# A sparse-expert decoder block: the last expert's turn written out, with its second layer in column halves, and regions that end without GpSimd's drain

**Trace summary.** The page is one execution under the profiler, slowest core; times in us unless marked ns, Lnnn a source line. Parts: engine busy times, 40 slices in busy tenths (PEclk is TensorE's granted clock), DMA queues, the critical chain, the costliest instruction groups (busy, mean ns, idle before and its releaser), DMA issues.

```text
span 1584.9 us, 19998 instructions
## 1 busy us (share of the span) xinstructions
PE 1510.9 (95%) x6807; PEld 1196.5 (75%) x6808; DVE 1294.1 (82%) x1185; ACT 997.0 (63%) x886; POOL 244.0 (15%) x136
## 2 busy tenths in 40 slices
PE   7999988899689999999999999999999999999994
PEld 4478875458568888888888888888888888888883
DVE  2578045553779999999999999999999999999992
ACT  3524343431467777777776777777767777777771
POOL 0024350200270101010100011100000111111100
PEclk9999999999689999999999999999999999999997
DMA  7112222111799999999999999999999999999980
GB/s 265 54 53 102 78 100 83 53 63 58 260 336 358 380 378 379 362 364 370 374 381 383 388 371 367 365 372 375 377 385 377 364 368 370 371 380 374 385 334 13
DMA packets 99684, 458.42 MB, mean 289 GB/s; under 512 B 15750, under 2 KB 18458, under 8 KB 66794
## 3 DMA queue, kind: packets, MB, share of 16 engines
q1 hardware_dynamic: 89034, 439.13, 71.1%
q0 software_dynamic: 10624, 18.95, 5.0%
HBM read 452.34 MB, written 23.51 MB: 300 GB/s over the span
## 4 chain that ended last, share of the span: by engine, by line
PE 69%; DVE 1%; DMA 1%; issue 1%; ACT 0%; SPq 0%; POOL 0%; ACTq 0%; POOLq 0%
PE bank L1575 22%; PE bank L1577 22%; PE bank L1576 22%; PE bank L1556 3%; DMA ring<-in_w_exp 1%; PE bank L1563 1%; DVE wl L1444 1%; PE bank L1549 0%; ACT x_sb_r L1362 0%; DVE pick L1433 0%; DVE xl L1450 0%; DVE rows_sb_r L1444 0%; ACT y L1377 0%; ACT wh L1362 0%; POOL out_y L1238 0%
## 5 line engine op out<-in xcount | busy, mean ns | idle before, releaser
L1444 DVE TENSOR_TENSOR wl<-ring,wh 128x2048 fp32r<-128x2048 f32 x256 | 578.4, 2287 | 39.1 <-ACT wh L1362 38.5
L1362 ACT ACTIVATE wh<-ring 128x2048 fp32r<-128x2048 f32 x252 | 475.8, 1916 | 43.6 <-DMA ring<-in_w_exp 37.4
L1575 PE MATMUL bank<-wh,xh 128*128 128x512 f32 x752 | 297.7, 396 | 1.6 <-DVE xl L1450 1.6
L1577 PE MATMUL bank<-wh,xl 128*128 128x512 f32 x752 | 294.2, 391 | 0.0
L1576 PE MATMUL bank<-wl,xh 128*128 128x512 f32 x752 | 293.7, 391 | 0.0
L1444 DVE TENSOR_TENSOR rows_sb_r<-ring,x_sb_r 128x2048 fp32r<-128x2048 f32 x128 | 287.6, 2284 | 3.0 <-ACT x_sb_r L1362 2.6
L1362 ACT ACTIVATE x_sb_r<-ring 128x2048 fp32r<-128x2048 f32 x128 | 240.6, 1913 | 27.2 <-DMA ring<-in_w_exp 27.0
L1233 POOL DMA_INDIRECT xg<-xn_rows,slot_tab x30 | 62.5, 2084 | 765.1 <-PE bank L1556 765.1
L1575 PEld LDWEIGHTS bank<-wh,xh 128*128 128x128 f32 x752 | 141.7, 188 | 37.3 <-issue 8.9
L1577 PEld LDWEIGHTS bank<-wh,xl 128*128 128x128 f32 x752 | 141.8, 189 | 30.2
L1576 PEld LDWEIGHTS bank<-wl,xh 128*128 128x128 f32 x752 | 141.9, 189 | 28.7
(11 more groups left out here) (285 smaller groups left out, 2288.5 us busy)
## 6 DMA issues: line engine op xcount, KB each, us to landing
ring<-in_w_exp SPq DMA_DIRECT2D x384, 1024.0 KB, 9.3
ring<-in_w_in SPq DMA_DIRECT2D x6, 2048.0 KB, 8.2
x_sb<-in_x SPq DMA_DIRECT2D x8, 512.0 KB, 4.2
ring<-in_w_out SPq DMA_DIRECT2D x2, 2048.0 KB, 8.7
ring<-in_w_proj_a SPq DMA_DIRECT2D x1, 2048.0 KB, 7.5
ring<-in_w_proj_b SPq DMA_DIRECT2D x1, 2048.0 KB, 7.7
xn_rows<-rows_sb SPq DMA_DIRECT2D x4, 512.0 KB, 2.6
out_y<-x_sb SPq DMA_DIRECT2D x4, 512.0 KB, 13.1
```

Of the source, the lines that this page charges most:

```text
L1362: act.activation(high(w), ring[:, q, :], ACT.Copy).then_inc(wh_set, 1)
L1444: dve.tensor_tensor(low(w), ring[:, q, :], high(w).bitcast(F32), ALU.subtract).then_inc(wl_set, 1)
L1575: pe.matmul(bank, a_high, high(w)[:, cols], start=start, stop=False)
L1577: return pe.matmul(bank, a_low, high(w)[:, cols], start=False, stop=stop)
```

**Timings so far.**

| what | value |
|---|---|
| time, median of 3 runs (lowest to highest) | 1587.1 us (1585.65 to 1588.13) |
| the profiled execution: its time, its span | 1586.62 us, 1584.9 us |
| TensorE matmul, weight load: busy share | 95%, 75% |
| VectorE, ScalarE, GpSimd: busy share | 82%, 63%, 15% |
| chain that ended last: share of TensorE | 69% |
| last expert's scatter: start on GpSimd | 1570.41 us |
| the last two scatters: median from issue to landing | 6.4 us |

**Task.**

```python
xb = x_pad[tok]                                   # the tokens of one expert, in blocks of 128
hb = xb @ w_exp1[e] + b_exp1[e]
hg = jnp.minimum(hb[:, :D_EXPERT], SWIGLU_LIMIT)
hu = jnp.clip(hb[:, D_EXPERT:], -SWIGLU_LIMIT, SWIGLU_LIMIT)
act = (hu + 1.0) * (hg * jax.nn.sigmoid(SWIGLU_ALPHA * hg))
y = act @ w_exp2[e] + b_exp2[e]
return y * g[:, None].astype(y.dtype)             # then summed into each token's row, onto x
```

**Change tried.** The loop over experts ends one turn earlier, and its last turn is written out on ScalarE, VectorE and TensorE. In it no further tokens are gathered or transposed. The last expert's activations are transposed before the fourth unit of the previous expert's second layer, and are turned into the buffers `xh` and `xl`, ahead of the last units' splits. The second layer of the last expert is done by column halves: all products of columns 0 to 511 into one bank, then those of columns 512 to 1023 into another; each half is evicted and scattered by itself, into rows of half the width, whose indices VectorE computes. Apart from that, all regions are opened with `no_gpsimd_drain=True`, and GpSimd waits for its own last writes where it did not before.

```diff
-        block = ctx.enter_context(nc.Block())
+        block = ctx.enter_context(nc.Block(no_gpsimd_drain=True))
...
+        half_row = sb("half_row", [P, 2], U32)
+        y_last = [hg[:, 0:512], hg[:, 512:1024]]
...
+        def scatter_half(pool, n):
+            return pool.indirect_dma_start(out=out_rows.rearrange("s (h n) -> (s h) n", h=2),
+                                           out_offset=bass.IndirectOffsetOnAxis(ap=half_row[:, n:n + 1], axis=0),
+                                           in_=y_last[n], in_offset=None, bounds_check=2 * S - 1, oob_is_err=False,
+                                           compute_op=ALU.add)
...
-                if e + 2 <= NE:
+                if e + 2 < NE:
                     pool.wait_ge(xT_ready, e * 2 + 4)
                     gather(pool, token_column(e + 2)).then_inc(gathered, 16)
                 pool.wait_ge(y_set, e * 2)
                 scatter(pool, e - 1).then_inc(y_free, 16)
-            pool.wait_ge(y_set, 2 * NE)
-            scatter(pool, NE - 1).then_inc(y_free, 16)
...
+            pool.wait_ge(keys_then_half_rows, 6)
+            pool.wait_ge(y_free, 16 * NE)
+            for n in range(2):
+                pool.wait_ge(y_set, 2 * NE + n - 1)
+                scatter_half(pool, n).then_inc(y_free, 16)
...
-            with act.Fori(1, NE) as e:
+            with act.Fori(1, NE - 1) as e:
...
-            for half in range(2):
-                upper_half(ah, half, aT_ready, 2 * NE - 1 + half, ah_set)
-            act.wait_ge(unit_used, number(NE, 4))
-            act.wait_ge(y_free, 16 * NE)
-            gated_rows(NE - 1)
+
+            split_high(NE - 1, AHEAD)
...
+            sigmoid(NE - 1)
+            for i in range(KD + AHEAD, PER_E + AHEAD - 1):
+                split_high(NE - 1, i)
+            for half in range(2):
+                upper_half(xh, half, aT_ready, 2 * NE - 1 + half, ah_set)
+            split_high(NE - 1, PER_E + AHEAD - 1)
+            act.wait_ge(unit_used, number(NE - 1, PER_E))
+            act.wait_ge(y_free, 16 * (NE - 1))
+            gated_rows(NE - 2)
+            for n in range(2):
+                act.wait_ge(slots_then_y_ready, n + 4)
+                act.activation(y_last[n], banks[n][:, :], ACT.Copy, scale=slot_tab[:, NE - 1, 1:2]).then_inc(y_set, 1)
...
-            with dve.Fori(1, NE) as e:
+            with dve.Fori(1, NE - 1) as e:
...
-                lower_half(al, ah, half, ah_set, 2 * NE - 1 + half, al_set)
...
+            split_low(NE - 1, KD + AHEAD)
+            activate(NE - 1)
+            dve.wait_ge(y_free, 16)
+            dve.tensor_scalar(half_row[:, 0:1], token_column(NE - 1), float(S), 2.0, ALU.min, ALU.mult
+                              ).then_inc(keys_then_half_rows, 1)
+            dve.wait_ge(keys_then_half_rows, 5)
+            dve.tensor_scalar(half_row[:, 1:2], half_row[:, 0:1], 1.0, None, ALU.add).then_inc(keys_then_half_rows, 1)
+            split_low(NE - 1, KD + AHEAD + 1)
+            for half in range(2):
+                lower_half(xl, xh, half, ah_set, 2 * NE - 1 + half, al_set)
+            for i in range(KD + AHEAD + 2, PER_E + AHEAD):
+                split_low(NE - 1, i)
...
+            def last_products_y():
+
+                for n in range(2):
+                    for k in range(KD):
+                        if n == 0 and k % 2 == 0:
+                            pe.wait_ge(wl_set, number(NE, k // 2) + 1)
+                        at = 1024 * (k % 2) + 512 * n
+                        last = three_products(banks[n][:, :], xh[:, k, :], xl[:, k, :], slot(k // 2, False, SPLIT),
+                                              slice(at, at + 512), k == KD - 1, k == 0)
+                    last.then_inc(slots_then_y_ready, 1)
...
-            with pe.Fori(1, NE) as e:
+            with pe.Fori(1, NE - 1) as e:
...
+            pe.wait_ge(hu_set, 2 * NE - 2)
+            products_h(NE - 1)
+            pe.wait_ge(al_set, 2 * NE - 2)
+            products_y(NE - 1, KD, range(0, 3))
             pe.wait_ge(act_set, NE)
-            pe.wait_ge(xl_set, 2 * NE + 2)
             for half in range(2):
                 transpose_half(sg, half, aT_ready)
-            pe.wait_ge(y_set, 2 * NE - 2)
-            products_y(NE, 0, range(4))
+            products_y(NE - 1, KD, range(3, 4))
+            pe.wait_ge(al_set, 2 * NE)
+            last_products_y()
```

More of the change, by code:

```diff
@@ L492, in _ @@
                                    ).then_inc(pool_step, 1)
+            pool.wait_ge(pool_step, 11)
         @block.scalar
@@ L1099, in _ @@
             pool.memset(xg[:, :], 0.0).then_inc(xg_zeroed, 1)
-            pool.memset(onesb[:, :], 1.0)
+            pool.memset(onesb[:, :], 1.0).then_inc(xg_zeroed, 1)
             pool.wait_ge(table_blank, 1)
-            pool.wait_ge(xg_zeroed, 1)
+            pool.wait_ge(xg_zeroed, 2)
             pool.indirect_dma_start(out=xg[:, :], out_offset=None, in_=w_exp2[0],
@@ L1241, in scatter @@
                                            compute_op=ALU.add)
-        keys_set = sem("keys_set")
+        def scatter_half(pool, n):
[3 more added lines that the diff above has]
+                                           compute_op=ALU.add)
+        keys_then_half_rows = sem("keys_then_half_rows")
         table_written, y_free = sem("table_written"), sem("y_free")
-        pick_set, slots_ready, slots_taken = sem("pick_set"), sem("slots_ready"), sem("slots_taken")
+        pick_set, slots_then_y_ready, slots_taken = sem("pick_set"), sem("slots_then_y_ready"), sem("slots_taken")
         gathered = sem("gathered")
@@ L1321, in _ @@
                 pool.dma_start(out_tiles[:, t, :], bias_part[t][:, :], accum_op=ALU.add).then_inc(primed, 16)
-            pool.wait_ge(keys_set, 4)
+            pool.wait_ge(keys_then_half_rows, 4)
             pool.wait_ge(table_blank, 17)
@@ L1343, in _ @@
                 scatter(pool, e - 1).then_inc(y_free, 16)
-            pool.wait_ge(y_set, 2 * NE)
-            scatter(pool, NE - 1).then_inc(y_free, 16)
-            pool.wait_ge(gathered, 16 * (NE + 1))
-            pool.wait_ge(y_free, 16 * (NE + 1))
+            pool.wait_ge(keys_then_half_rows, 6)
[3 more added lines that the diff above has]
+                scatter_half(pool, n).then_inc(y_free, 16)
+            pool.wait_ge(gathered, 16 * NE)
+            pool.wait_ge(y_free, 16 * (NE + 2))
         @block.scalar
@@ L1421, in _ @@
                 gated_rows(e - 1)
+            split_high(NE - 1, AHEAD)
             for half in range(2):
-                upper_half(ah, half, aT_ready, 2 * NE - 1 + half, ah_set)
-            act.wait_ge(unit_used, number(NE, 4))
-            act.wait_ge(y_free, 16 * NE)
-            gated_rows(NE - 1)
+                upper_half(ah, half, aT_ready, 2 * NE - 3 + half, ah_set)
+            for i in range(AHEAD + 1, KD + AHEAD):
+                split_high(NE - 1, i)
+            sigmoid(NE - 1)
+            for i in range(KD + AHEAD, PER_E + AHEAD - 1):
+                split_high(NE - 1, i)
+            for half in range(2):
[7 more added lines that the diff above has]
+                act.activation(y_last[n], banks[n][:, :], ACT.Copy, scale=slot_tab[:, NE - 1, 1:2]).then_inc(y_set, 1)
         @block.vector
@@ L1478, in table_keys @@
                                          tables["e_iota"].unsqueeze(1).to_broadcast([P, NT, NE]), ALU.mult, ALU.add
-                                         ).then_inc(keys_set, 1)
-                dve.wait_ge(keys_set, 1)
+                                         ).then_inc(keys_then_half_rows, 1)
+                dve.wait_ge(keys_then_half_rows, 1)
                 dve.tensor_tensor(hot[:, :, :, :], hot[:, :, :, :], key[:, :, :].unsqueeze(2).to_broadcast([P, NT, TK, NE]),
[L1482 to L1486, removed]
+                                  ALU.mult).then_inc(keys_then_half_rows, 1)
+                dve.wait_ge(keys_then_half_rows, 2)
+                dve.tensor_reduce(choice_key[:, :, :], hot[:, :, :, :], AX.X, ALU.add).then_inc(keys_then_half_rows, 1)
+                dve.wait_ge(keys_then_half_rows, 3)
+                dve.tensor_copy(slot_of[:, :, :], choice_key[:, :, :]).then_inc(keys_then_half_rows, 1)
             pick_tokens(0)
@@ L1491, in _ @@
                               ).then_inc(b2_low_set, 1)
-            dve.wait_ge(slots_ready, 1)
+            dve.wait_ge(slots_then_y_ready, 1)
             take_slots(0)
@@ L1497, in _ @@
                               ).then_inc(b2_low_set, 1)
-            dve.wait_ge(slots_ready, 2)
+            dve.wait_ge(slots_then_y_ready, 2)
             take_slots(1)
@@ L1511, in _ @@
                 if i == 5:
-                    dve.wait_ge(slots_ready, 3)
+                    dve.wait_ge(slots_then_y_ready, 3)
                     take_slots(2)
@@ L1538, in _ @@
                     split_low(e, i)
+            split_low(NE - 1, AHEAD)
             for half in range(2):
-                lower_half(al, ah, half, ah_set, 2 * NE - 1 + half, al_set)
```

(16 more changed lines are left out.)

**Effect.** The edit saved 1.1% of the run time.

The kernel took 1568.93 us (median of 4 runs, 1566.26 to 1570.71) against 1586.38 us before (median of 4): a ratio of 0.9887, 95% interval 0.9874 to 0.9899, or 17.5 us less. The forecast was 1575.5 us with a range from 1571.0 to 1580.5.

What follows compares the result with a forecast made beforehand. The prediction took the end, where the change acts, to be a serial tail. Savings of 7.2 + 0.6 + 0.7 + 3.5 less 0.3, about 11.7 us, gave 1575.5 us, range 1571.0 to 1580.5.

Steps and rivals of the forecast that it cites:

- TensorE's last product: End of the last expert's second layer: last products start at about 1550 us without a pause, ending 7.2 us earlier.
- the price of the drain: Region ends without GpSimd's drain, at three boundaries on the path: 1.2 us saved at each, 3.5 us together.
- The step from the last product to the last scatter: Program's end: with column halves, the second half waits for one eviction, not two, 0.6 us less.
- The overlap that the prediction counted on: Last expert's scatters: the first half's lands under the second half's products; counted within perhaps 0.7 us less in landing.
- The landing: Last expert's scatters: each moves half the bytes and the first lands under products, perhaps 0.7 us less.
- VectorE's last split: Last expert's turn: this split, at about 1554.4 us, may hold TensorE for 0.3 us, counted as a loss.
- The way to the other side: Written-out turn: code fetch slows 192 TensorE products to 0.43 us steps, adding 38 us, about 1613 us; slower given 0.02.

**Why the prediction was right in its direction and too small in its size.**

The main cause: the change took about 18 us out of the profiled span (1584.9 to 1566.9 us). 9.2 us of it came from leaving out GpSimd's drain at the ends of two regions: 2.3 us behind routing, 6.9 us at the end of the program. 7.0 us came from TensorE's last product ending sooner, and 1.6 us from the sooner start and landing of the last scatter (0.4 and 1.2). The rest is 0.2 us, scattered over the other stages. The drain alone makes 5.7 of the 5.8 us by which the forecast fell short: it was taken at 3.5 us and was worth 9.2.

The step that failed was the price of the drain, a term that was put far too low. The prediction took 1.2 us for each of three boundaries between regions, 3.5 us in all, from one row, GpSimd's idle 2.93 us at the start of the experts' region. It measured nothing at the first boundary, 2.3 us at the second, and 6.9 us at the third. That the drain is the cause, and not the new scatter, was shown by taking the parts apart:

- With the regions changed alone, and the old turn with its whole scatter kept, the kernel took 1577.6 against 1587.2 us, and the time from the last landing to the read of the flag fell from 7.3 to 0.4 us.
- With the new turn alone and the drain kept, that time stayed at 7.3 us, and the kernel took 1576.5 us.
- With the drain put back at the end of the experts' region only, it was 7.3 us again.

At the first boundary there was nothing to win: GpSimd had been idle for 91 us before routing began, and routing began 0.3 us after TensorE's last product of the mixers with the drain, and 0.4 us after it without.

At the second boundary the 2.3 us look like a wait and not like work of GpSimd. With the drain the experts began 0.3 us after the landing of the one DMA that GpSimd issues in routing, in both traces that have it (landing at 414.6 us and start at 414.9 before the change, 413.9 and 414.2 with the new turn alone), although GpSimd issued it 7.4 us after the start of routing in the one and 6.3 us after it in the other. Without the drain they began 1.7 us ahead of the landing (412.55 against 414.2 us). Two traces fit this, and no run tests it. So GpSimd's idle time, from which the prediction sized the drain, was no price that carries over to another boundary.

The row that would have sized the third boundary was in the profile of before: the list of DMA issues has the last scatter landing 6.2 us after its start at 1570.41 us, so at 1576.6, and the flag is read at 1583.9, while all engines and DMA queues show nothing in between. The prediction looked at the scatter's start, not at the silence behind its landing. GpSimd's own row for the scatter ends after 1.55 us, and doesn't show when the data has moved. The Trainium skill says so in "Perfetto Trace Analysis", section "DMA Instruction — SWDGE (GPSIMD)": the end that the profiler gives for such a DMA is the end of writing its descriptors, not of moving the data. The trace agrees, with 1.55 us against a landing after 6.2.

The other steps, one by one:

- TensorE's last product was forecast 7.2 us sooner, and came 7.0 us sooner behind the clipping of the last expert's gate. The reason was the one given: VectorE wrote the low half of the activations behind two splits, TensorE stood still for 5.59 us, and eight of the first ten steps after that took 0.43 instead of 0.23 us each. With the old order put back inside the new turn, a pause of 5.58 us and the slow steps came back, and 6.2 of the 7.0 us were lost. The Trainium skill gives, in "TensorE: Matmul & The Clock Gate", section "Part 1: The HAM clock gate (the "warmup" mystery)", 426.7 ns from start to start for 512 columns at 1.2 GHz and 215.7 ns at 2.4 GHz. The trace agrees with the first (0.43 us); at the granted clock of 1.00 it shows 0.23 us, a little more than the second, and here the measurement decides.
- The step from the last product to the last scatter was forecast 0.6 us shorter, and became 0.4 us shorter. The overlap that the prediction counted on failed: the first half's scatter was to land under the second half's products, but it waited for the previous expert's scatter, which landed only at 1557.73 us (8.23 us after its start), so it started at 1558.55, as the products ended, and the second half's at 1560.41, behind it on GpSimd. With the old order put back inside the new turn the previous scatter had landed in time, the first half's scatter did start under the products, and the step was 1.46 us, 0.6 us shorter than before.
- The landing was forecast 0.7 us shorter, and became 1.2 us shorter (5.0 against 6.2 us). With one whole scatter in place of the halves it took 5.9 us, so about 0.9 us came from the halves alone, without the overlap that the forecast had counted in; that the forecast of 0.7 us lies near this is in part luck. That kernel took 1569.8 us, which its interval does not tell from the change.
- VectorE's last split was forecast to hold TensorE for 0.3 us, and did: ahead of the last expert's fourth unit two steps took 0.40 and 0.34 us instead of 0.23, about 0.3 us more together, and the split had ended at 1551.56 us, just before the product that starts at 1551.62. The longer pause of 1.30 us lies ahead of the transposes, on the activations themselves, and the prediction did not have it.
- The way to the other side, slow fetching of code that runs once, did not come: the first products of the written-out second layer kept the 0.23 us step, at a granted clock of 1.00.

**What to carry to other kernels.**

Read the end of a program from the landing of its last transfer to the last instruction of the span: a stretch in which no engine and no queue shows work is a cost by itself, and here it was worth 6.9 of the 18 us, wholly in the region's closing drain. Price each boundary from its own rows rather than by one average: the same drain cost nothing, 2.3 and 6.9 us at three places, once hidden, once as long as a DMA was still under way, and once behind the last landing. Before a serial tail, order the in-order engine that feeds it by what TensorE waits for next; putting the last activations' transposes and their two parts ahead of the last unit and its splits, on TensorE, ScalarE and VectorE, gave 6.2 us at equal work, part of it by keeping the clock up.

**What the runs showed of the hardware.**

- A drain of GpSimd has no fixed price. Behind routing, with one DMA of GpSimd still under way, it cost 2.3 us, and the next region began 0.3 us after that DMA's landing in both traces with the drain, 1.7 us ahead of it after the change. Behind the experts' region, with 86 DMAs, it cost 6.9 us on top of the last landing. Right behind another drain, with no DMA in between, it cost at most 0.4 us with the barrier, in one execution. What sets the 6.9 us was not separated.
- Neither size of the last scatter changed that: 7.3 us from landing to the read of the flag with a whole scatter and with halves.
- The scatter of the expert before the last occupied GpSimd for 3.1 to 3.5 us in every kernel with the new turn, and for 1.9 and 2.2 us in the two with the old one; the runs don't show why.
